# A transformer block on eight cores: six f32 projections replaced by three bf16 products each, in another step order

**Profile.** One profiled execution on the slowest core, in us unless ns is written; L12 is line 12 of the kernel. 1 busy time (PEld: TensorE's weight loads), 2 busy tenths in 40 slices (PEclk: granted clock), 3 DMA queues, 4 the chain that ended last, 5 costly groups with the idle time before them and its releaser, 6 DMA issues.

```text
span 705.3 us, 6141 instructions; the slowest of 8 cores (700.4 to 705.3 us)
## 1 busy us (share of the span) xinstructions
PE 564.8 (80%) x1922; PEld 292.7 (41%) x1922; DVE 381.2 (54%) x1084; ACT 160.2 (23%) x361; POOL 198.8 (28%) x200
## 2 busy tenths in 40 slices
PE   4899979999989999889575965875775775786785
PEld 1455748545545645883232422332332232332331
DVE  4832662543427041637839549358367467476344
ACT  5833353101011200223202112021111112121112
POOL 0323230220052300324362322522522432423320
PEclk9989879999999899999897877977987977887899
DMA  8992201669968746499999999999999999999994
GB/s 254 317 332 81 60 31 39 200 191 269 297 198 276 240 150 206 165 306 335 334 335 332 329 336 335 331 333 332 335 333 336 330 337 338 330 337 331 334 340 168
DMA packets 30705, 190.32 MB, mean 270 GB/s; under 512 B 3536, under 2 KB 3792, under 8 KB 9680
## 3 DMA queue, kind: packets, MB, share of 16 engines
q0 software_dynamic: 18432, 134.23, 56.5%
q1 hardware_dynamic: 11664, 54.95, 24.9%
q10 hardware_dynamic: 576, 0.74, 0.5%
HBM read 189.38 MB, written 0.52 MB: 269 GB/s over the span
## 4 chain that ended last, share of the span: by engine, by line
PE 47%; DMA 26%; DVE 18%; issue 5%; ACT 2%; POOL 1%; SPq 0%; POOLq 0%; ACTq 0%; DVEq 0%
DMA rows<-in_experts,idx 24%; PE main L867 10%; PE main L890 9%; PE main L846 4%; PE main L847 4%; PE main L848 4%; PE main L1082 4%; DVE junk L1509 3%; PE main L1057 2%; DMA stage<-in_split_units 1%; DVE w L1158 1%; DVE match L1495 1%; DVE match L1496 1%; DVE chosen L1497 1%; PE misc L873 1%
## 5 line engine op out<-in xcount | busy, mean ns | idle before, releaser
L890 PE MATMUL main<-rows,diag 128*128 128x512 f32 x508 | 270.6, 696 | 107.6 <-ACT diag L671 107.6
L1509 DVE CUSTOM_DVE_ANT_0 junk<-rows,x_expert 128x1024 f32<-128x1024 f32 x128 | 154.2, 1226 | 128.8 <-DMA rows<-in_experts,idx 128.5
L890 PEld LDWEIGHTS main<-rows,diag 128*128 128x128 f32 x508 | 111.4, 225 | 266.9 <-issue 136.1
L641 POOL DMA_INDIRECT rows<-in_experts,idx x128 | 136.3, 1065 | 256.3 <-PE main L890 213.3
L846 PE MATMUL main<-w,x_split 128*128 128x512 bf16 (+1 forms) x192 | 70.9, 369 | 17.6 <-DVE w L1158 12.6
L847 PE MATMUL main<-w,x_split 128*128 128x512 bf16 (+1 forms) x192 | 70.9, 369 | 0.0
L848 PE MATMUL main<-w,x_split 128*128 128x512 bf16 (+1 forms) x192 | 70.5, 367 | 0.0
L820 ACT ACTIVATE gel<-hid 128x4 f32<-128x4 f32 (+2 forms) x37 | 7.6, 205 | 251.8 <-DVE hid L1509 251.8
L867 PE MATMUL main<-wf_gate,x_own_turned 128*128 128x512 f32 x96 | 43.2, 604 | 0.0
L671 ACT ACTIVATE diag<-con,fac 128x128 f32<-128x128 f32 x127 | 41.0, 390 | 8.3 <-DVE fac L1126 8.3
L846 PEld LDWEIGHTS main<-w,x_split 128*128 128x128 bf16 x192 | 20.0, 104 | 38.1 <-issue 10.7
(11 more groups left out here) (307 smaller groups left out, 586.1 us busy)
## 6 DMA issues: line engine op xcount, KB each, us to landing
wf_gate<-in_units SPq DMA_DIRECT2D x12, 1024.0 KB, 10.0
wf_wq<-in_units SPq DMA_DIRECT2D x8, 1024.0 KB, 9.7
x_rows<-in_x_rows SPq DMA_DIRECT2D x8, 512.0 KB, 10.2
wf_br<-in_units SPq DMA_DIRECT2D x4, 1024.0 KB, 10.2
wf_out<-in_units SPq DMA_DIRECT2D x4, 1024.0 KB, 9.2
x_turned<-in_x_turned SPq DMA_DIRECT2D x7, 512.0 KB, 11.0
stage<-in_split_units SPq DMA_DIRECT2D x12, 256.0 KB, 10.6
more_stage<-in_split_units SPq DMA_DIRECT2D x12, 256.0 KB, 10.2
```

The lines of the kernel that those rows point to most:

```text
L641: pool.indirect_dma_start(buf[n % NBUF][:, :], None, ins["experts"], bass.IndirectOffsetOnAxis(idx[:, n:n + 1], 0)).then_inc(got[n % NBUF] ...
L890: mm = pe.matmul(sum_ps[j][:, :], diag[:, n % 8, :], buf[n % NBUF][:, D + j * HALF:D + (j + 1) * HALF], start=False, stop=n == SLOTS - 2)
L1509: dve.tensor_tensor_reduce(junk[:, n % 2, :], buf[n % NBUF][:, 0:D], xe[:, :], 1.0, 0.0, ALU.mult, ALU.add, hid[:, n:n + 1]).then_inc(dott ...
```

**Starting point.**

| what | us |
|---|---|
| median of 3 runs | 712.89 |
| lowest and highest | 710.46, 715.98 |
| the profiled execution, its own time | 707.16 |
| span of its slowest core (core 3), first to last instruction | 705.3 |
| spans of all cores | 700.4 to 705.3 |
| mean granted TensorE clock, cores | 0.884 to 0.910 |

**Task.**

```python
n = rms_norm(h, norm_mix)
z = n @ w_in                      # q, k, v, g of retention; u of S5; q of memory attention; 3 gates
ret = retention(rope(q), rope(k), v) ...; ssm = s5(u) ...
mem_n = rms_norm(mem, norm_mem)   # 256 memory rows of 1024
k_m, v_m = split(mem_n @ w_mem_kv)
mattn = softmax(q_m k_m / 8) v_m
merged = sum over the branches of sigmoid(gate_b) * (branch_b @ w_branch_b)
h = h + merged @ w_out
q = rms_norm(h) @ peer_w_q        # 8 heads; keys 2 x 128; the best 16 pairs per head and row
h = h + sum over 128 chosen experts of gelu(x . u_e) * w_e * v_e
y = rms_norm(h)
```

**Change tried.** Nothing moves in the gather. In the part ahead of it:

1. **Three bf16 products** take the place of f32 products for the memory (`mk`, `mv`), the gates 0, 1 and 2, and q. g, the gates 3 to 5 and `out` stay in f32. The split is made without new space for the weights: a f32 word is seen as two bf16, its upper half is the high part as it stands, and VectorE writes the low part over its lower half (steps `("lo", unit, half)`, ten instructions of 128x2048). So both parts of a weight lie 4 bytes apart from column to column. The inputs are split too: the memory (`memsplit`: ScalarE high, VectorE low, 128x2048) and the own block (`xg`, 128x1024). TensorE now waits for VectorE where it waited for the DMA.
2. **Squares of the memory** come from ScalarE alone: the memory is loaded a second time, row by row (`mem_rows`, 1 MB), and two Square instructions with an accumulator give the sums. The step `memsum` and its TensorE work go, and GpSimd makes the root (`root`).
3. **Step order.** All eight low parts of uq now stand ahead of step `("k", 1)`, not four. `("x", 5)` goes ahead of `("k", 4)` and of the readout of v 4 on ScalarE; before it stood behind `("v", 4)`. `("x", 6)` goes ahead of `mk`. `("k", 5)` goes between `mk` and `mv`; the four `lturn` stand together behind v 5. `("qkturn", 0)` goes behind `("gate", 3)` and the second `bu`. The copy of the state is its own step `stateout` behind q.

The diff, cut to its core:

```diff
-        *v[6:], ("ropesin",), *pair("v", 0, 6, 8), ("rows", 0), ("rows", 1), ("k", 0), *uq[:4], ("k", 1), *uq[4:], ("v", 0), ("tokens", 2), ("v", 1),
+        *v[6:], ("ropesin",), *pair("v", 0, 6, 8), ("rows", 0), ("rows", 1), ("k", 0), *uq, ("k", 1), ("v", 0), ("tokens", 2), ("v", 1),
...
+    wparts = {u: wf[u][:, :, :].bitcast(BF16).rearrange("p k (n c) -> p k n c", c=2) for u in FILL_ORDER if u in PARTED}
...
+    mem_rows = at("w", 5 * 16384 + 8192, "mem_rows", [P, 2, D])
+    mem_split = at("w", 5 * 16384 + 8192, "mem_split", [P, KD, 2, MEM], BF16)
+    xg = at("xn", 0, "x_own_split", [P, KD, 2, P], BF16)
...
             elif k == "rest":
                 sp.dma_start(con[:, CON_FIRST:], ins["con"][:, CON_FIRST:]).then_inc(rest_in, 16)
+                sp.dma_start(mem_rows[:, :, :], ins["mem_rows"]).then_inc(memrows_in, 16)
                 sp.dma_start(mem_t[:, :, :], ins["mem_turned"]).then_inc(mem_in, 16)
...
             elif k == "memsq":
-                act.wait_ge(mem_in, 16)
-                act.activation(mem_sq[:, :, :], mem_t[:, :, :], ACT.Square).then_inc(memsq_ready, 1)
+                act.wait_ge(memrows_in, 16)
+                for mt in range(2):
+                    i = act.activation(mem_rows[:, mt, :], mem_rows[:, mt, :], ACT.Square, accum_out=mem_ss[:, mt:mt + 1])
+                i.then_inc(memsq_ready, 1)
+            elif k == "memsplit":
+                act.wait_ge(memg_ready, 1)
+                act.wait_ge(memsq_ready, 1)
+                act.activation(mem_split[:, :, 0, :], mem_t[:, :, :], ACT.Copy).then_inc(memhi_done, 1)
+            elif k == "xg":
+                act.wait_ge(xg_own, 1)
+                act.wait_ge(sq_done, TURN_OF[HB - 1] + 1)
+                act.activation(xg[:, :, 0, :], xo[:, :, :], ACT.Copy).then_inc(xg_hi, 1)
...
+        def project_parts(s, unit, tokens):
+            ps = free(s)
+            for kd in range(KD):
+                if kd % 4 == 0:
+                    parts_done(pe, unit, kd // 4)
+                mm = three(ps, lambda i: tokens[:, kd, i, :], lambda i: wparts[unit][:, kd, :, 1 - i], kd == 0, kd == KD - 1)
+            return mm
...
-                            mm = pe.matmul(out_ps, wu[:, kd, cols], mem_t[:, kd, :], start=kd == 0, stop=kd == KD - 1)
+                            mm = three(out_ps, lambda i: wu[:, kd, cols, 1 - i], lambda i: mem_split[:, kd, i, :], kd == 0, kd == KD - 1)
                         else:
-                            mm = pe.matmul(out_ps, mem_t[:, kd, cols], wu[:, kd, SW:2 * SW], start=kd == 0, stop=kd == KD - 1)
+                            mm = three(out_ps, lambda i: mem_split[:, kd, i, cols], lambda i: wu[:, kd, SW:2 * SW, 1 - i], kd == 0, kd == KD - 1)
...
+            elif k == "lo":
+                _, unit, half = s
+                rows = slice(4 * half, 4 * half + 4)
+                fill_done(dve, unit, half)
+                tt(wparts[unit][:, rows, :, 0], wf[unit][:, rows, :], wparts[unit][:, rows, :, 1], ALU.subtract).then_inc(parted, 1)
+            elif k == "memsplit":
+                dve.wait_ge(memhi_done, 1)
+                tt(mem_split[:, :, 1, :], mem_t[:, :, :], mem_split[:, :, 0, :], ALU.subtract).then_inc(memlo_done, 1)
+            elif k == "xg":
+                dve.wait_ge(xg_hi, 1)
+                tt(xg[:, :, 1, :], xo[:, :, :], xg[:, :, 0, :], ALU.subtract).then_inc(xg_done, 1)
```

More of the change, by code:

```diff
@@ L137, in pair, with lo @@
         return [("part", (name, b), first, last), ("part", (name, b + 1), first, last)]
+    def lo(*unit):
+        return [("lo", unit if len(unit) > 1 else unit[0], half) for half in range(2)]
     uq, k, v = split("uq"), split("k"), split("v")
@@ L148, in make_steps @@
-        ("gate", 0), fill("gate", 3), ("mtab", 1), ("k", 6), ("mtab", 2), fill("gate", 2), ("gate", 1), fill("q"), ("gm", 0), ("gm", 1),
+        ("rows", 4), ("u", 3), ("state", 3), ("s5", 1), ("tokens", 5), ("u", 4), ("memsq",), ("memroot",), ("memgain",), ("x", 5), ("k", 4), ("bturn",),
+        ("memdiag",), ("memsplit",), *lo("mem"), ("v", 4), ("s5", 2), ("rows", 5), ("memrow",), ("tokens", 6), ("u", 5), ("state", 4), ("x", 6), ("mk",), ("s5", 3),
+        ("rows", 6), ("k", 5), ("xg",), ("mv",), fill("gate", 0), fill("gate", 1), ("s5", 4), ("v", 5), ("lturn", 0), ("lturn", 1), ("lturn", 2), ("lturn", 3),
@@ L149, in make_steps @@
+        *lo("gate", 0), ("mtab", 0), ("u", 6), ("state", 5), *lo("gate", 1), ("mtab", 1), ("k", 6),
+        ("gate", 0), fill("gate", 3), ("mtab", 2), fill("gate", 2), ("gate", 1), fill("q"), ("gm", 0), ("gm", 1),
         ("v", 6), ("gm", 2), ("gm", 3))
[L150 to L153, removed]
+    put(("u", OWN), fill("g"), ("cs", OWN), *lo("gate", 2), ("state", HB - 1), ("gm", 4), ("gm", 5), ("k", OWN), fill("gate", 4),
+        ("gate", 2), fill("br", 0), *lo("q"), ("uturn",), ("gm", 6), ("gm", 7), ("v", OWN), fill("gate", 5), ("carry",), ("bu", 0),
+        ("scan", 0), ("q", OWN), fill("out", 0), ("stateout",), ("qkturn", 1), ("unturn", 0, 0), ("gate", 3), fill("br", 1),
+        ("bu", 1), ("late",), ("scan", 1), ("qkturn", 0), ("unturn", 0, 1), ("g", OWN), fill("out", 1), ("score",), ("ascore", 0), ("ascore", 1),
@@ L172 @@
 STEPS = make_steps()
+LO_NO = {s: n for n, s in enumerate([s for s in STEPS if s[0] == "lo"])}
+PARTED = {s[1] for s in LO_NO}
 PARTS = {s[1] for s in STEPS if s[0] == "part"}
@@ L178 @@
                "br": "dve", "out": "dve", "wq": "act"}
-MISC_READER = {"bturn": "dve", "lturn": "act", "memsum": "dve", "memrow": "dve", "uturn": "dve", "gm": "dve", "qkturn": "act",
+MISC_READER = {"bturn": "dve", "lturn": "act", "memrow": "dve", "uturn": "dve", "gm": "dve", "qkturn": "act",
                "score": "dve", "mix": "dve", "rturn": "dve", "ascore": "act", "aturn": "act", "amix": "dve", "mturn": "dve",
@@ L456, in fill_done, with parts_done @@
         eng.wait_ge(filled[slot][half], 16 * (1 + sum(SLOT_OF[u] == slot for u in FILL_ORDER[:FILL_ORDER.index(unit)])))
+    def parts_done(eng, unit, half):
+        eng.wait_ge(parted, LO_NO[("lo", unit, half)] + 1)
     def x_low(eng, b):
@@ L748, in _ @@
                     i.then_inc(main_out["act"], 1)
-            elif k == "state" and s[1] == HB - 1:
+            elif k == "stateout":
                 act.wait_ge(state_full, HB)
-                act.wait_ge(sq_done, OWN + 1)
+                by_pe(act, ("q", OWN))
                 act.activation(state[:, :], state_ps[:, :], ACT.Copy).then_inc(state_out, 1)
@@ L868, in project_whole, with project_own, turn @@
             return mm
-        def turn(s, parts):
+        def project_parts(s, unit, tokens):
             ps = free(s)
-            for i, part in enumerate(parts):
+            for kd in range(KD):
[3 more added lines that the diff above has]
+            return mm
+        def project_own(s, unit):
+            return project_parts(s, unit, xg) if unit in PARTED else project_whole(s, unit, xo)
+        def turn(s, pieces):
+            ps = free(s)
+            for i, part in enumerate(pieces):
                 mm = pe.transpose(ps[:, i * P:(i + 1) * P], part, ident)
```

48 lines of the change are left out of this document (16 added, 32 removed).

**After the run.** Faster: a run takes 3.5% less time than it did.

The changed kernel takes 688.09 us (median of 4 runs, 686.87 to 688.77), the kernel before 713.33 (4 runs, 710.46 to 715.98): the ratio is 0.9645, interval 0.9605 to 0.9685, so 25.2 us less where 24.0 were forecast. The profiled execution took 688.25.

A forecast was written before the change was run, and what follows sets the result against it. TensorE's time, holes and lost clock ahead of the gather were taken to count one for one, the gather having its own length. Gains of 32.2 less 8.2 added gave 24.0 us: 712.9 to 689, range 683 to 697.

The forecast's parts named there:

- R5: Rival: the front gets shorter but the gather does not follow, as it lengthens; 713 us, chance 0.03.
- The sign of more than 405 us: Gather stage: the forecast was to count as wrong if the gather takes more than 405 us.
- a: TensorE, six projections in bf16 at the packed pace: gates 0 to 2 and q win 6.8 us, mk and mv 3.3.
- b: TensorE, squares of the memory: 4.57 us of work go, 2.2 come back from the clock in v 4; together 6.8.
- c: TensorE, block 5's low part earlier: the 4.84 us hole ahead of u 5 and the low clock behind it go; 7.8.
- added 8.2: Cost subtracted: 0.3 at the memory's low parts, 4.8 of wait at `lturn`, 3.1 of lowered clock behind it.
- d: Start of the kernel: u 1 ends earlier with u's low parts together; 2.0 to 4.6 us, 3.3 taken.
- The added hole: TensorE waits 4.7 us more at `lturn` for `lam_t`, with clock 0.5 behind it counted as 3.1.
- e: Turn of q behind gate 3: saves 2.5 us of wait, 0.7 in the turn, 1.0 in gate 3; 4.2.
- VectorE's share: Low parts added on VectorE: 2.3 us each for 2048 elements, 5.1 the upper end; 26.5 us in all.
- R2: Rival: interleaved halves slow on TensorE (f32 pace) and on VectorE (5.1 per low part); 717 us, chance 0.05.
- R3: Rival: VectorE alone late, low parts at 5.1; 708 us in full (0.03), 699 with half (milder form 0.10).

The follow-up runs named there:

- gates_f32: Changed kernel with gates 0, 1, 2 and q by f32 products again; 711.53 to 713.47 us with slow-clock cores, start of `g` 4.8 us later.
- after2: The changed kernel run again without edit for another profile; profiled execution 679.39 us, three others 704.45 to 705.88.
- after: The changed kernel's first profile; the profiled execution took 688.25 us.
- before2: The kernel before, run again without edit for a second profile; first gather at 284.3 us on core 3, 312.1 on core 0.
- x5_late: Changed kernel with block 5's split behind v 4 again; `g` starts at 190.4 us against 187.9, no whole time given.
- uq_back: Changed kernel with the last four low parts of u's weights behind the rotation of k 1 again; `g` 2.6 us later, no whole time given.
- sums_back: Changed kernel with sixteen one-column f32 products put ahead of the turns of B; `g` starts at 187.1 us against 187.9, no whole time given.

**Why the prediction was right, and where its steps were not.**

The bound was read rightly: the front of the program counts one for one, and the gather follows with its own length. R5 is out: undisturbed, the gather takes 412.6 us in one kernel and 412.3 in the other. The sign of more than 405 us was badly put. I had counted 134.2 MB at full rate; from the first index to the end it is 411 to 419 us in every profile, and it was 418.1 before the change.

That the measured 25.2 lies so near to 24.0 is in part luck. The steps forecast 24.0 at the front, and the undisturbed profiles have 21.0 at `g` and 21.6 at the first gather. The two medians are 25.2 apart (22.5 to 28.2 by the interval of their ratio). What lies between is of the size by which executions differ: 5.8 us in the gather of the two profiles, 5.1 the other way in the 0.81. I don't assign it.

*a.* 10.1 were taken. Gates and q run in 5.42 us a unit rather than 5.18, as a product with interleaved columns costs 0.226 and not 0.216 us: 4 x (6.87 - 5.42) = 5.8, where 6.8 was taken and gates_f32 measured 4.8. mv takes 48 x 0.1133 = 5.44, 0.2 over the forecast, and mk its 5.24. Both were left in bf16 in every run, so no run shows what they are worth at `g`. The packed pace was the right end, 4.5% off. The sentence of the Trainium skill on the lines of 16 bytes (SBUF — State Buffer, "Door 1: The DMA port swizzle") would have this loss at nothing; the trace agrees in that nothing like a factor of 2 appears, and differs by those 4.5%.

*b and c.* 6.8 and 7.8 were taken and stood in the sum at full value. Undone one at a time they are worth nothing (-0.7) and 2.5 us at `g`. Here the sum's method failed: the holes and the clock are where I had put them, but part of TensorE's work ahead of `lturn` was no longer on the path once ScalarE and VectorE, with their chain to `lam_t`, set the end of that stretch. The prediction had the counterpart in its added 8.2 (the hole with its clock), so b + c - 8.2 = 6.4 was its net; but it subtracted as a separate term what was really a limit on the other two. It said itself that the hole would shrink by what came later, and drew this for d and a only. What b and c are worth once the hole is gone wasn't tried; these numbers would be those of the sum only there.

*The added hole.* 4.7 was forecast (4.8 in its sum) and 3.7 measured, with 3.1 forecast for the clock behind it and some 2.5 measured. The place and the cause (`lam_t`, waited for by the turns) were right. Its cure was in reach of the prediction, which had named u 6 as queued behind the waiting turn.

*d.* 3.3 taken, the middle between two ends; 2.7 measured at the readout of u 0 and 2.6 at `g`.

*e.* 4.2 taken, 5.1 measured: the wait was 3.9, not 2.5, for TensorE comes sooner.

*VectorE's share.* A low part takes 2.6 us, not 2.3 and far from 5.1; R2 and R3 are out. The sentence of the Trainium skill on the shared port (GPSIMD Engine Reference, "1. Specifications") was weighed as a reason for 5.1. The trace agrees that the two engines get in each other's way, but the prediction had the wrong one pay. On core 0 of after2, VectorE and then GpSimd, whose instruction on 128x1 elements takes 0.19 us when it next comes, at 105.99:

```profile
85.09 5.00 DVE L1191 TENSOR_TENSOR wf_mem<-wf_mem 128x2048 bf16<-128x2048 f32 x2
89.99 1.20 DVE L1259 TENSOR_TENSOR ang<-small,con 128x1024 f32<-128x1024 f32 x1
```

```profile
85.70 5.54 POOL L572 TENSOR_SCALAR stat<-stat 128x1 f32<-128x1 f32 x1 [3.40 <-ACT x_rows L708]
```

GpSimd had begun 0.6 us behind VectorE and ends with VectorE's third instruction, at 91.2. In the same way the first half of the rotation of k OWN takes it 5.5 us beside the two low parts of q, and that of q 0.73 alone. The 2.55 us of the earlier trace rows are the other order: there GpSimd's instruction had begun first (93.99 to 97.59), and VectorE's, begun at 96.12, ends 1.1 us behind it. So in these rows the one that begins second takes longer. No low part began while such an instruction of GpSimd ran, and TensorE waits for nothing that GpSimd makes in after or after2. By this reading neither engine's delay there cost time.

The cost that came was the wait of TensorE for the memory's low parts, 1.5 us where 0.3 stood. The chain of core 5 in the first profile shows the step that was missing, GpSimd's gain and ScalarE's copy ahead of VectorE:

```profile
77.33 4.44 POOL mem_t L600
81.79 1.92 ACT mem_split L724
83.77 2.17 issue
85.94 5.06 DVE wf_mem L1191 x2
```

The prediction walked VectorE alone there and had it begin the memory's low part right behind the copies. It waited for ScalarE's high part, and ScalarE for the whole of GpSimd's gain. No wait of more than 0.2 us for `wf_gate` and none for `wf_q` is in any profile, so the thin cover held.

The misses on single terms are 1.2 us more wait at `wf_mem`, 1.2 in a and 0.7 in d, against 1.8 less for the hole and 0.9 more from e. Together they would make 0.4 of the 3.0 that the front fell short. What makes up the rest, among terms that can't be added singly, stays open.

**What to carry to other kernels.**

Before adding up what each removed wait is worth, walk both engines to the next place where one waits for the other: gains ahead of such a place are worth at most what the other engine leaves, and a run that undoes one of them shows nothing of it. When such a hole opens at a small step, look at what is queued behind it that is ready; moving it ahead won the hole and the clock behind it. And compare landmarks of undisturbed cores when a fraction of a per cent is in question: here the times of whole runs differed by 5 us and more for reasons outside the kernel.

**What the runs showed of the hardware.**

A third level of the granted clock, 0.81, with TensorE busy all the time. It came in the kernel before and in the changed one, in pairs of neighbouring cores (in before2 cores 0, 1, 4 and 5; in gates_f32 2 to 5; in x5_late 4 to 7; in uq_back 4 and 5), for 100 us and more, and once in stretches of up to 15 us on all eight. On such a pair, where it lasted to the first gather, that was some 23 to 30 us later (312.1 against 284.3 in before2). The Trainium skill ("TensorE: Matmul & The Clock Gate", "Seeing it yourself") tells of 13/16 of the clock for a whole die once three of its cores run dense matmuls, as a peak-current limit; 13/16 is 0.81, and the level agrees. That it takes the whole die does not agree: in before2 cores 0 and 1 stood at 0.81 while 2 and 3 of the same die had 1.00. It also stayed away in after2's profile, with the same kernel and all eight cores at work; what brings it on stays open.

Behind the wait of 3.7 us at the turns the clock fell on all eight cores of after2 and on seven of eight in the first profile (0.55 on core 3); on core 1 there it stayed at 1.00. Behind the wait of 1.7 to 2.0 us at the same place it stayed at 1.00 on the eight cores of sums_back and the four of x5_late. Without any wait it also stood at 0.72 over 78 to 90 us on core 1 of sums_back, where the one-column products are.

Of VectorE and GpSimd, working at the same time on instructions of the kinds shown above, the one that began second took longer: GpSimd 5.54 us rather than 0.19, VectorE 2.55 rather than 1.22.
